# A third late expert, and four modulation units moved into the router's gap

## The chip, the core and the metric

The kernel runs on one core of a Trainium2 chip. The core has the engines TensorE (PE, with its weight loads PEld), VectorE (DVE), ScalarE (ACT), GpSimd (POOL) and SyncE (SP), each with a queue of its own that is worked off in order; SP, ACT and POOL issue the DMAs. Everything waits through semaphores. The metric is the time of one execution on the device, in microseconds (us).

## The reference

One inference step of a trunk of two layers, for 128 context tokens and 256 latent tokens (384 together, three blocks of 128), each of 1,024 values:

```python
for l in range(DEPTH):                                    # two layers
    sh1, sc1, g1, sh2, sc2, g2 = split(silu(cond) @ w_mod[l] + b_mod[l], 6)   # for c_ctx and for c
    h = modulate(rms_norm(y, norm1_g[l]), sh1, sc1)
    op = even_mixer(h, ...) if l % 2 == 0 else fourier_mix(h, w_fnet)
    y = y + g1 * op
    y = y + g2 * hier_moe(modulate(rms_norm(y, norm2_g[l]), sh2, sc2), ...)
y = rms_norm(y, final_norm_g)
```

`even_mixer` is a convolution module beside differential attention, with one input and one output projection. `fourier_mix` is a two-dimensional DFT over tokens and channels and a product with `w_fnet`. `hier_moe` routes each token to one of four groups and to two of its four experts, so to 2 of 16 experts, and adds their gated MLPs by weight: `silu(x @ w_gate) * (x @ w_up)`, then `@ w_down`, with 512 hidden values. All is float32.

## The kernel before

**Rings of weights.** Weights come in units of 1 MB (8 KB in each partition). Before an expert stage, units go through `raw`, a ring of six slots; the split of a unit into two parts for exact products takes six more slots, `H` and `L`. In the expert stage the twelve together are the ring `wring`. `PLAIN_BEFORE`, `PLAIN_N` and `spot` (lines 52 to 61) say where in the ring's order the plain units stand, the 48 units of `w_mod`, which need no split. SP issues all weight loads in one written order (lines 408 to 443); each load waits until the unit six places ahead (twelve in the expert stage) was used (`freed`, `expert_freed`). The order around the change: units 12 to 39, four units of `w_out_even`, the 96 units of layer 0's experts (six each: four for gate and up, two for down), units 40 to 45, the check for an overfull expert, units 46 and 47, four units of `w_fnet`, the experts of layer 1.

**Modulation units.** `plain(q, bank)` (line 701) multiplies one unit of `w_mod` with the two conditions in 8 matmuls on TensorE; four units make one row of a set, `rows(ci, bank)` (line 1171) copies it out of PSUM on ScalarE and stores it to `modx`, and `finish(m)` on GpSimd makes the set. Units 40 to 43 are the scale, 44 to 47 the gate, of the second half of layer 1. They run behind layer 0's expert stage (lines 1096 to 1099), their rows behind the squares (lines 1322, 1323).

**Router.** At the end of `project` (line 730) the last partial logits are computed (line 782), ScalarE copies them (line 1339), three matmuls gather them (lines 785 to 787), and `route` on VectorE (line 1391) finds experts, places and weights, in turns with two matmuls that count (lines 965, 966). GpSimd scatters the tokens to `xs` by expert (line 627), TensorE picks the rows of expert 0 itself (`x_picked`, line 977), and the rows of the others are gathered, three groups each (line 632), and transposed by VectorE (`x_transposed`, line 1774).

**Expert stage.** For each expert TensorE does `into_hidden` in two halves, then `out_of_hidden` of the expert before it; ScalarE applies SiLU and copies the result out (`y_rows`, line 1351), VectorE multiplies and transposes (`hidden`, line 1784), GpSimd scatters the rows to `ysl` (line 640). The last `LATE` = 2 experts (14 and 15) are not scattered: their rows stay in `yrow` and `yrow15`. For them the router leaves, for each token and late expert, its place and its weight in `wcol`; ScalarE stores these columns to `wcd` and, behind expert 0's copy, loads them back as rows `wrow` into every partition (lines 1371 to 1374). VectorE waits for them behind expert 1 and makes of them the matrices `share` (lines 1803 to 1807), zeroes `h` and goes on with expert 2, whose first step transposes the rows of expert 3.

**End of the stage.** GpSimd waits until all scatters landed and four buffers are zero, then gathers, for each block of tokens, the two rows of each token (`pairs`, lines 657 to 664). VectorE combines them by weight, times the gate, into `y` (lines 1820 to 1828). TensorE multiplies `share` with the late rows (`late`, line 1077): two blocks at once, the third when the first was added, since it takes the same PSUM banks. VectorE adds them (lines 1857 to 1861). Then come, for layer 1, ScalarE's squares, GpSimd's root, VectorE's normalization `norm(2)`, the splits of `w_fnet` (ACT `split`, DVE `rest`) and the DFT in two stages. `load_par(2)` loads shift and scale, `dftt` the DFT tables (lines 667 to 676).

Of the kernel before, what the change touches and what calls it, by code (L numbers as in the profile page):

```python
# [18 lines left out]
TOK = 384  # L19
# [32 lines left out]
PLAIN_BEFORE = (0, 6, 10, 62)  # L52
PLAIN_N = (8, 4, 28, 8)
PLAIN_0 = tuple(sum(PLAIN_N[:i]) for i in range(4))
# [9 lines left out]
def ring(g):  # L64

    return spot(g if g < WF else g - WF + 62)
# [8 lines left out]

def plain_ring(q):

    part = sum(q >= q0 for q0 in PLAIN_0) - 1
    return PLAIN_AT[part] + q - PLAIN_0[part]

# [14 lines left out]
LATE = 2  # L95
# [55 lines left out]
def build(nc, x_prompt, x_sample, cache_k, cache_v, c, c_ctx, w_mod, b_mod, norm1_g, norm2_g, w_in_even,  # L151
# [8 lines left out]
    with ctx:  # L160
# [55 lines left out]
        ga = place("ga", 1024, over=o_s + 12288)  # L216
        gb = place("gb", 1024, over=o_s + 16384)
        pairs = [(xg1[:], h[:, 1, :]), (h[:, 2, :], xg[:]), (ga[:], gb[:])]
        yrow15 = place("yrow15", 768, f32, [3, 256], over=o_th + 9216)
        share = place("share", LATE * GROUPS * TOK, f32, [LATE, GROUPS, TOK], over=o_tl)  # L220
# [3 lines left out]
        xTo = place("xTo", 1024, f32, [8, 128], over=o_s + 12288)  # L224
        hTo = place("hTo", 512, f32, [4, 128], over=o_s + 16384)
# [49 lines left out]
        wcd = nc.dram_tensor("wcd", [2, 12, 128], f32).ap()  # L275
# [41 lines left out]
        s_wcol, s_wrow, s_oc = sem("late_columns_then_pairs_zero"), sem("late_rows"), sem("late_added")  # L317
# [27 lines left out]
        def _(sp):  # L345
# [25 lines left out]
            def load_expert(l, e, at, u, i=None):  # L371
# [9 lines left out]
                sp.dma_start(wring[:, m % RING, :], expert_src(l, e, (0, 2, 1, 3, 4, 5)[u])).then_inc(s_raw[m % RING], 16)  # L381
# [73 lines left out]
        def overflow_pool(pool, l):  # L455
# [4 lines left out]
            with pool.If(cnt > CAP):  # L460
# [13 lines left out]
                for t in range(TB):  # L474
                    hold(pool, O["i"], 51 + t + 1)
                    for k, dst in enumerate(pairs[0]):
# [3 lines left out]
                            bounds_check=SLOTS - 1, oob_is_err=False).then_inc(O["g"], 16)  # L480


        @block.gpsimd
        def _(pool):
# [55 lines left out]
            for l in range(2):  # L540
# [117 lines left out]
                pool.wait_ge(s_wcol, 2 * l + 2)  # L658
# [7 lines left out]

                if l == 0:
# [4 lines left out]
                if l == 0:  # L672
                    pool.wait_ge(s_gu, 1)
# [10 lines left out]
        def _(pe):  # L684
# [45 lines left out]
            def project(g0, l):  # L730
# [79 lines left out]
            for l in range(2):  # L810
# [163 lines left out]
                def wait_load(m, i):  # L974
                    pe.wait_ge(s_raw[m % RING], count(16 * loads_seen(l, m), i, 8))
# [924 lines left out]
```

## Time and profile before

| | us |
|---|---|
| median of 3 runs | 1026.24 |
| lowest, highest | 1025.13, 1030.88 |
| the profiled execution | 1025.93 |
| its span on the core | 1024.1 |

The span is the time between the first and the last instruction that the profile shows; 1.8 us lie around it. Times in the rows below are counted from its start. A row of a timeline gives start, length, engine, line, operation, what is written and read, the shapes and the number of instructions, and in brackets how long the engine had been idle and what released it. Line 686 is the helper that records every matmul. `DMA wrow<-wcd` in the chain of waits is a stretch in which the chain waited for that transfer.

### The profile page before, as it was taken

What the parts mean: (1) busy time and instruction counts of PE and PEld (TensorE: products, weight loads), DVE (VectorE), ACT (ScalarE), POOL (GpSimd) and SP (SyncE); (2) the same over time, 40 slices, a digit from 0 to 9 for tenths busy, and PEclk for the clock granted to TensorE, in tenths of its full rate; (3) what the DMA queues carried; (4) which work ended last, traced back from release to release, by engine and by line L of the source; (5) the groups of instructions that cost most, each with busy time, mean ns of one, the idle gap of its engine ahead of it and who ended that gap; (6) DMA issues with size and microseconds to landing.
All of it is one profiled execution on the core that took longest, in us unless ns stands there. A gap on an engine that the chain in (4) does not pass through costs nothing.

```text
span 1024.1 us, 27156 instructions
## 1 busy us (share of the span) xinstructions
PE 885.5 (86%) x12106; PEld 667.0 (65%) x12106; DVE 411.8 (40%) x645; ACT 194.3 (19%) x389; POOL 324.7 (32%) x351
## 2 busy tenths in 40 slices
PE   4699977766959999999999577998799999999982
PEld 2599944446946767777777344696566777777762
DVE  1479979652273232122122652134623211211345
ACT  1454157341111001000010032122100100100101
POOL 3347824210015233433552112001324334344131
PEclk9899989967967999999999878998599999999996
DMA  9994649992177999999999798013689999999951
GB/s 358 323 353 141 231 147 376 405 381 115 42 295 275 400 415 414 417 416 413 416 408 411 290 308 317 1 42 155 261 326 410 413 412 418 415 413 416 414 193 62
DMA packets 82968, 317.89 MB, mean 310 GB/s; under 512 B 16203, under 2 KB 35039, under 8 KB 58192
## 3 DMA queue, kind: packets, MB, share of 16 engines
q1 hardware_dynamic: 59840, 272.12, 67.3%
q0 software_dynamic: 17408, 41.00, 11.0%
q10 hardware_dynamic: 5648, 3.75, 1.2%
q8 instruction: 53, 0.87, 0.3%
q14 instruction: 19, 0.16, 0.0%
HBM read 306.14 MB, written 22.71 MB: 321 GB/s over the span
## 4 chain that ended last, share of the span: by engine, by line
PE 71%; DMA 12%; DVE 8%; ACT 4%; issue 4%; POOL 1%; ACTq 1%; SPq 0%; DVEq 0%; POOLq 0%
PE ps L686 70%; DMA raw<-in_w_mod 2%; DMA wrow<-wcd 2%; DMA raw<-in_w_in_even 1%; DMA raw<-in_w_out_even 1%; DMA raw<-in_w_fnet 1%; DMA xg<-ysl,die 1%; DMA ysl<-yrow,stab 1%; DMA par<-modd 1%; DVE y L1828 1%; ACTq L1179 1%; PE ps L744 1%; DVE share L1806 1%; DMA h<-ysl,die 0%; DVE tmp L1598 0%
## 5 line engine op out<-in xcount | busy, mean ns | idle before, releaser
L686 PE MATMUL ps<-wring,xT 128*32 128x256 f32 x6144 | 342.6, 383 | 7.8 <-DVE xT L1781 3.3
L686 PEld LDWEIGHTS ps<-wring,xT 128*32 128x32 f32 x6144 | 239.4, 111 | 105.0 <-issue 8.2
L686 PE MATMUL ps<-wring,hT 128*32 128x256 f32 x3072 | 172.5, 379 | 1.9 <-issue 1.9
L640 POOL DMA_INDIRECT ysl<-yrow,stab x84 | 83.8, 998 | 257.8 <-ACT yrow L1355 240.4
L686 PEld LDWEIGHTS ps<-wring,hT 128*32 128x32 f32 x3072 | 120.8, 110 | 47.3 <-issue 2.8
L1788 DVE TENSOR_TENSOR hid<-ps,sg 128x384 f32<-128x384 f32 x32 | 17.7, 555 | 289.1 <-ACT sg L1349 289.1
L632 POOL DMA_INDIRECT xg<-xs,stab x90 | 91.8, 1020 | 35.4 <-issue 26.2
L686 PE MATMUL ps<-H,hTh 128*128 128x256 f32 x336 | 100.3, 299 | 0.0
L686 PE MATMUL ps<-H,hTl 128*128 128x256 f32 x336 | 98.2, 292 | 0.0
L686 PE MATMUL ps<-L,hTh 128*128 128x256 f32 x336 | 98.2, 292 | 0.0
L686 PE MATMUL ps<-raw,cS 128*32 128x256 f32 x768 | 55.4, 432 | 28.0 <-DMA raw<-in_w_mod 27.9
L1661 DVE SCALAR_TENSOR_TENSOR conv<-zpad,cw,conv 128x399 f32<-128x399 f32 x90 | 76.4, 900 | 0.4
L1349 ACT ACTIVATE sg<-ps 128x384 f32<-128x384 f32 x32 | 15.7, 490 | 315.8 <-PE ps L686 315.8
L1781 DVE STREAM_TRANSPOSE xT<-xg 128x768 f32<-128x768 f32 x30 | 47.9, 1596 | 65.0 <-DMA xg<-xs,stab 64.9
L686 PEld LDWEIGHTS ps<-H,hTh 128*128 128x128 f32 x336 | 67.9, 202 | 2.2 <-issue 2.1
L686 PEld LDWEIGHTS ps<-H,hTl 128*128 128x128 f32 x336 | 67.8, 202 | 0.0
L686 PEld LDWEIGHTS ps<-L,hTh 128*128 128x128 f32 x336 | 67.6, 201 | 0.0
L495 POOL TENSOR_SCALAR small<-small 128x3 f32<-128x3 f32 (+2 forms) x9 | 2.7, 297 | 183.3 <-DVE small L1765 145.9
L567 POOL TENSOR_TENSOR conv<-conv,prod 128x399 f32<-128x399 f32 x30 | 40.6, 1352 | 62.2 <-ACT prod L1237 59.3
L686 PEld LDWEIGHTS ps<-raw,cS 128*32 128x32 f32 x768 | 23.9, 120 | 52.5 <-DMA raw<-in_w_mod 22.8
L1355 ACT ACTIVATE yrow<-ps 128x768 f32<-128x768 f32 x32 | 25.9, 810 | 151.8 <-PE ps L686 151.8
L1528 DVE TENSOR_TENSOR L<-raw,H 128x2048 fp32r<-128x2048 f32 x18 | 43.7, 2433 | 26.2 <-ACT H L1134 26.2
(268 smaller groups left out, 906.0 us busy)
## 6 DMA issues: line engine op xcount, KB each, us to landing
wring<-in_w_gate_exp SPq DMA_DIRECT2D x64, 1024.0 KB, 12.5
wring<-in_w_up_exp SPq DMA_DIRECT2D x64, 1024.0 KB, 13.8
wring<-in_w_down_exp SPq DMA_DIRECT2D x64, 1024.0 KB, 16.9
raw<-in_w_mod SPq DMA_DIRECT2D x48, 1024.0 KB, 10.2
raw<-in_w_in_even SPq DMA_DIRECT2D x10, 1024.0 KB, 21.6
par<-modd POOLq DMA_DIRECT2D x10, 1024.0 KB, 12.5
raw<-in_w_out_even SPq DMA_DIRECT2D x4, 1024.0 KB, 13.0
raw<-in_w_fnet SPq DMA_DIRECT2D x4, 1024.0 KB, 13.0
```

What stands on the lines that cost most here:

```text
L567: nc.gpsimd.tensor_tensor(conv[:, 0, :], conv[:, 0, :], prod[:, tap % 2, :], ALU.add).then_inc(s_ptap, 1)
L632: pool.indirect_dma_start(out=xg3[e % 2][:, s, :], out_offset=None, in_=xs4, in_offset=bass.IndirectOffsetOnAxis(ap=stab[:, 16 * s + e:16 ...
L640: pool.indirect_dma_start(out=ysl4, out_offset=bass.IndirectOffsetOnAxis(ap=stab[:, 16 * s + e:16 * s + e + 1], axis=0), in_=yrow3[:, s, : ...
L686: return nc.tensor.matmul(out, a, b, start=start, stop=stop)
L744: last = nc.tensor.transpose(ps[:, bank, 128 * t:128 * t + 128], y[:, t, 128 * k:128 * k + 128], ident)
L1179: act.dma_start(modx[ci // 3, cond, D * (ci % 3):D * (ci % 3) + D].rearrange("(j n) -> j n", j=4), quads(mrow2[:, ci % 2, :], cond)).then_ ...
L1349: nc.scalar.activation(sg3, hid_ps[:, :, 0, :], ACT.Silu).then_inc(s_sg, 1)
L1355: nc.scalar.activation(yrow15[:] if e + 1 == NE else yrow3, ps[:, 5:8, 0:256], ACT.Copy).then_inc(s_yev, 1)
L1528: nc.vector.tensor_tensor(L[:, g % SPL, :], raw[:, ring(g) % RAW, :], H[:, g % SPL, :].bitcast(f32), ALU.subtract).then_inc(s_lo, 1)
L1661: ins = nc.vector.scalar_tensor_tensor(out=conv[:, cc, :], in0=src, scalar=cw[:, cc, tap:tap + 1], in1=conv[:, cc, :], op0=ALU.mult, op1=A ...
L1781: nc.vector.transpose(xT[:, e % 2, :, :].rearrange("p s (k n) -> p s k n", k=8), xg3[e % 2].rearrange("p s (n k) -> p s k n", k=8)).then_i ...
L1788: nc.vector.tensor_tensor(hid3, hid_ps[:, :, 1, :], sg3, ALU.mult).then_inc(s_hid, 1)
```

## The change

There are three late experts, 13 to 15. Expert 13 stays in `yrow`, 14 in the new `yrow14`, 15 in `yrow15`; `wcol`, `wcd`, `wrow` and `share` grow by half, and `wrow` now lies over `par`. The pair of the first block is gathered into `par[:, 0]` instead of the third block's into `ga`, `gb`; these zeros are written behind the `share` products instead of at the end of the stage. The loads that overwrite `par` wait until the first block is added, the load of the DFT tables until all three blocks are. The late matmuls run block by block, over three experts each.

Units 40 to 43 are loaded behind `w_out_even` and used on both sides of the matmuls that gather the logits; their row is copied behind the router's exponentials. Units 44 to 47 stay behind the expert stage, now loaded ahead of the overfull check. Since four units more stand ahead of layer 0's experts, the experts' slots turn by four: `slot(l, m)` replaces `m % RING`.

```diff
-PLAIN_BEFORE = (0, 6, 10, 62)
-PLAIN_N = (8, 4, 28, 8)
+PLAIN_BEFORE = (0, 6, 10, 14, 62)
+PLAIN_N = (8, 4, 28, 4, 4)
+def slot(l, m):
+    j = m % RING
+    return spot(STREAM[l] + j) % RAW if j < RAW else j
-LATE = 2
+LATE = 3
-        pairs = [(xg1[:], h[:, 1, :]), (h[:, 2, :], xg[:]), (ga[:], gb[:])]
+        pairs = [(par[:, 0, 0, :], par[:, 0, 1, :]), (xg1[:], h[:, 1, :]), (h[:, 2, :], xg[:])]
-        wrow = place("wrow", 4 * TOK, f32, [4, TOK], over=o_s + 12288)
+        wrow = place("wrow", 2 * LATE * TOK, f32, [2 * LATE, TOK], over=o_par)
...
                 load(ring(WOUT + j), wout[:, :, 256 * j:256 * j + 256], k=8)
+            mod_loads(40, 44)
...
                 if l == 0:
-                    mod_loads(40, 46)
+                    mod_loads(44, 48)
                 overflow_loads(l)
                 if l == 0:
-                    mod_loads(46, 48)
...
-                pool.wait_ge(s_wcol, 2 * l + 2)
+                pool.wait_ge(s_wcol, 3 * l + 2)
...
+                pool.wait_ge(s_wcol, 3 * l + 3)
                 if l == 0:
                     pool.wait_ge(s_mdone, 32)
                     load_par(2)
                 else:
                     pool.dma_start(par[:, 0, 0, :], final_norm_g.partition_broadcast(128)).then_inc(s_par, 16)
                 if l == 0:
-                    pool.wait_ge(s_gu, 1)
+                    pool.wait_ge(s_gu, 3)
                     pool.dma_start(dftt[:], dft).then_inc(s_dft, 16)
...
                 chunk_logits(3).then_inc(s_lgT, 1)
+                pe.wait_ge(s_yo, n0 + 4)
+                if l == 0:
+                    plain(40, 4)
+                    plain(41, 4)
                 pe.wait_ge(s_lgc, l + 1)
-                pe.wait_ge(s_yo, n0 + 4)
                 for t in range(TB):
                     last = mm(ps[:, 6, 20 * t:20 * t + 20], lgT[:, 128 * t:128 * t + 128], cst[:, C_SEL:C_SEL + 20], True, True)
                 last.then_inc(s_lg, 1)
+                if l == 0:
+                    plain(42, 4)
+                    plain(43, 4)
...
-                late(0, 0)
-                pe.wait_ge(s_yev, NE * (l + 1))
-                late(0, 1).then_inc(s_oc, 1)
-                late(1, 0)
-                late(1, 1).then_inc(s_oc, 1)
-                pe.wait_ge(s_gu, 3 * l + 1)
-                late(2, 0)
-                late(2, 1).then_inc(s_oc, 1)
+                for t in range(TB):
+                    if t == 2:
+                        pe.wait_ge(s_gu, 3 * l + 1)
+                    for e in range(LATE):
+                        if t == 0 and e == LATE - 1:
+                            pe.wait_ge(s_yev, NE * (l + 1))
+                        last = late(t, e)
+                    last.then_inc(s_oc, 1)
                 if l == 0:
                     pe.wait_ge(s_gu, 2)
-                    for q in range(40, 48):
-                        plain(q, 4 + q // 44)
+                    for q in range(44, 48):
+                        plain(q, 5)
...
-                    rows(7, 4)
...
                 nc.scalar.activation(rt[:, 303:306], rt[:, 300:303], ACT.Exp).then_inc(s_re, 1)
+                if l == 0:
+                    rows(7, 4)
...
-                    if (e or l) and e + 1 < NE:
+                    if (e or l) and e <= NE - LATE:
                         act.wait_ge(s_ysc, count(48 * ((NE - LATE) * l + e), i, 48))
...
-                        nc.vector.scalar_tensor_tensor(out=share[:, e, s, :], in0=wrow[:, e, :], scalar=cst[:, C_EU + s:C_EU + s + 1],
+                        nc.vector.scalar_tensor_tensor(out=shares[e][:, s, :], in0=wrow[:, e, :], scalar=cst[:, C_EU + s:C_EU + s + 1],
                                                        in1=wrow[:, LATE + e, :], op0=ALU.is_equal, op1=ALU.mult)
                 nc.vector.memset(h[:, 1:3, :], 0.0)
+                link(nc.vector.memset(rt[:, 718:719], 0.0))
+                nc.vector.memset(par[:, 0, :, :], 0.0)
...
-                for t in (xg1, xg, ga, gb):
+                for t in (xg1, xg):
                     last = nc.vector.memset(t[:], 0.0)
...
                     link(nc.vector.tensor_tensor(y[:, t, :], y[:, t, :], second, ALU.add))
+                    if t == 0:
+                        nc.vector.memset(rt[:, 718:719], 0.0).then_inc(s_wcol, 1)
```

## Rows read from the trace of the kernel before

**Rows 1.** The page: busy time, share of the span and instructions by engine.

```profile
PE 885.5 (86%) x12106; PEld 667.0 (65%) x12106; DVE 411.8 (40%) x645; ACT 194.3 (19%) x389; POOL 324.7 (32%) x351
```

**Rows 2.** Timeline, TensorE, expert 3 of layer 0: start, length, instructions, idle before and releaser.

```profile
361.49 10.57 PE L686 MATMUL ps<-wring,xT 128*32 128x256 f32 x192 [2.02 <-DVE xT L1781]
```

**Rows 3.** The chain of waits, in order of time: the late rows' load in both layers.

```profile
343.99 10.19 DMA wrow<-wcd
...
767.10 9.44 DMA wrow<-wcd
```

**Rows 4.** Timeline, VectorE, around that load in layer 0.

```profile
354.20 3.27 DVE L1806 SCALAR_TENSOR_TENSOR share<-wrow,cst 128x384 f32<-128x384 f32 x6 [13.37 <-DMA wrow<-wcd]
357.84 1.76 DVE L1808 MEMSET h<- 128x2048 f32 x1 [0.38 <-issue]
```

**Rows 5.** DMA queues and their packets, 343 to 356 us.

```profile
DMA packets 924, 5.31 MB, mean 409 GB/s; under 512 B 192, under 2 KB 192, under 8 KB 425
...
q10 hardware_dynamic: 144, 0.79, 14.9%
```

**Rows 6.** Timeline, TensorE, layer 0's router and first expert.

```profile
291.89 0.84 PE L686 MATMUL ps<-cst,lgT 128*128 128x20 f32 x6 [0.58 <-ACT lgT L1339]
...
301.49 11.80 PE L686 MATMUL ps<-oh,h 128*128 128x96 f32 x48 [2.13 <-DVE oh L1464]
314.25 12.67 PE L686 MATMUL ps<-wring,xT 128*32 128x256 f32 x192 [0.96 <-ACT xT L1364]
```

**Rows 7.** Windows: PE, PEld, DVE, ACT, POOL busy, granted clock, DMA share, GB/s.

```profile
304.00:312.00 8.00, 8.00 (x35) 8.00 (x35) 6.92 (x35) 0.00 (x0) 5.17 (x6) 0.50 0.58 229
```

**Rows 8.** Timelines, VectorE and (last row) GpSimd: expert 1's rows in layer 0.

```profile
322.00 1.65 DVE L1781 STREAM_TRANSPOSE xT<-xg 128x768 f32<-128x768 f32 x1 [9.81 <-DMA xg<-xs,stab]
327.52 0.56 DVE L1788 TENSOR_TENSOR hid<-ps,sg 128x384 f32<-128x384 f32 x1 [3.87 <-ACT sg L1349]
...
317.06 1.07 POOL L632 DMA_INDIRECT xg<-xs,stab  x1 [4.21 <-DMA xs<-h,di]
```

**Rows 9.** Timeline, TensorE, from the end of layer 0's experts into layer 1.

```profile
573.81 4.56 PE L686 MATMUL ps<-yrow,share 32*128 32x256 f32 x48 [3.74 <-issue]
...
588.79 4.25 PE L686 MATMUL ps<-yrow,share 32*128 32x256 f32 x48 [6.29 <-DVE y L1861]
592.97 5.39 PE L686 MATMUL ps<-raw,cS 128*32 128x256 f32 x96
...
620.20 5.03 PE L686 MATMUL ps<-dftt,h 128*128 128x256 f32 x7 [5.65 <-DVE P L1755]
```

**Rows 10.** Timeline, SyncE's queue, same stretch.

```profile
543.04 52.78 SPq L369 DMA_DIRECT2D raw<-in_w_mod  x8
595.87 13.24 SPq L369 DMA_DIRECT2D raw<-in_w_fnet  x4
```

**Rows 11.** Timeline, VectorE, same stretch.

```profile
570.35 0.75 DVE L1824 TENSOR_SCALAR xg<-xg,rt 128x1024 f32<-128x1024 f32 x1 [9.73 <-DMA h<-ysl,die]
...
583.47 1.22 DVE L1828 TENSOR_TENSOR y<-y,gb 128x1024 f32<-128x1024 f32 x1
...
594.37 1.23 DVE L1861 TENSOR_TENSOR y<-y,h 128x1024 f32<-128x1024 f32 x1
...
604.40 1.23 DVE L1577 TENSOR_TENSOR h<-h,par 128x1024 f32<-128x1024 f32 x1
...
617.09 2.29 DVE L1528 TENSOR_TENSOR L<-raw,H 128x2048 fp32r<-128x2048 f32 x1 [0.72 <-ACT H L1134]
```

**Rows 12.** Timeline, GpSimd, same stretch.

```profile
537.00 0.97 POOL L640 DMA_INDIRECT ysl<-yrow,stab  x1 [0.30 <-issue]
...
559.20 1.05 POOL L661 DMA_INDIRECT xg<-ysl,die  x1 [5.86 <-DMA ysl<-yrow,stab]
```

**Rows 13.** Timeline, TensorE, end of layer 1.

```profile
995.92 5.46 PE L686 MATMUL ps<-yrow,share 32*128 32x256 f32 x96 [3.47 <-issue]
1004.61 4.55 PE L686 MATMUL ps<-yrow,share 32*128 32x256 f32 x48 [3.22 <-DVE y L1861]
```

More of the change, by code:

```diff
@@ L49, in transfer @@
     return first_of(e) + u if u < 4 else first_of(e + 1) + u if e + 1 < NE else 6 * NE - 6 + u
-PLAIN_BEFORE = (0, 6, 10, 62)
-PLAIN_N = (8, 4, 28, 8)
-PLAIN_0 = tuple(sum(PLAIN_N[:i]) for i in range(4))
+PLAIN_BEFORE = (0, 6, 10, 14, 62)
+PLAIN_N = (8, 4, 28, 4, 4)
+PLAIN_0 = tuple(sum(PLAIN_N[:i]) for i in range(5))
 PLAIN_AT = tuple(g + q for g, q in zip(PLAIN_BEFORE, PLAIN_0))
@@ L215, in build @@
         junk = place("junk", 768, f32, [3, 256], over=o_s + 18432)
-        ga = place("ga", 1024, over=o_s + 12288)
-        gb = place("gb", 1024, over=o_s + 16384)
-        pairs = [(xg1[:], h[:, 1, :]), (h[:, 2, :], xg[:]), (ga[:], gb[:])]
+        pairs = [(par[:, 0, 0, :], par[:, 0, 1, :]), (xg1[:], h[:, 1, :]), (h[:, 2, :], xg[:])]
         yrow15 = place("yrow15", 768, f32, [3, 256], over=o_th + 9216)
-        share = place("share", LATE * GROUPS * TOK, f32, [LATE, GROUPS, TOK], over=o_tl)
-        wrow = place("wrow", 4 * TOK, f32, [4, TOK], over=o_s + 12288)
+        yrow14 = place("yrow14", 768, f32, [3, 256], over=o_tl + 9216)
+        shares = [place(f"share{e}", GROUPS * TOK, f32, [GROUPS, TOK], over=o)
+                  for e, o in enumerate((o_tl, o_tl + 4608, o_s + 16896))]
+        wrow = place("wrow", 2 * LATE * TOK, f32, [2 * LATE, TOK], over=o_par)
         oh = place("oh", 288, f32, [3, CAP], over=o_s + 12288)
         iota = place("iota", 128, over=o_s + 16384)
-        xTo = place("xTo", 1024, f32, [8, 128], over=o_s + 12288)
-        hTo = place("hTo", 512, f32, [4, 128], over=o_s + 16384)
+        xTo = place("xTo", 768, f32, [8, CAP], over=o_s + 12288)
+        hTo = place("hTo", 384, f32, [4, CAP], over=o_s + 15360)
         P = place("P", 3072, f32, [2, 2, 768], over=o_s)
@@ L974, in wait_load @@
                 def wait_load(m, i):
-                    pe.wait_ge(s_raw[m % RING], count(16 * loads_seen(l, m), i, 8))
+                    pe.wait_ge(s_raw[slot(l, m)], count(16 * loads_seen(l, m), i, 8))
                 def x_picked():
@@ L1077, in late @@
                 def late(t, e):
-                    rows = (yrow3, yrow15)[e]
+                    rows = (yrow3, yrow14, yrow15)[e]
                     for s in range(GROUPS):
@@ L1083, in late @@
                             g = slice(32 * j, 32 * j + 32)
-                            last = mm(late_ps[t][:, j, :], share[g, e, s, 128 * t:128 * t + 128], rows[g, s, :],
+                            last = mm(late_ps[t][:, j, :], shares[e][g, s, 128 * t:128 * t + 128], rows[g, s, :],
                                       e + s == 0, e + s == LATE + GROUPS - 2)
                     return last
-                late(0, 0)
-                pe.wait_ge(s_yev, NE * (l + 1))
-                late(0, 1).then_inc(s_oc, 1)
-                late(1, 0)
-                late(1, 1).then_inc(s_oc, 1)
-                pe.wait_ge(s_gu, 3 * l + 1)
-                late(2, 0)
-                late(2, 1).then_inc(s_oc, 1)
+                for t in range(TB):
[6 more added lines that the diff above has]
+                    last.then_inc(s_oc, 1)
                 if l == 0:
                     pe.wait_ge(s_gu, 2)
-                    for q in range(40, 48):
-                        plain(q, 4 + q // 44)
+                    for q in range(44, 48):
+                        plain(q, 5)
         def overflow_act(act, l):
@@ L1459, in route @@
             link(V.scalar_tensor_tensor(out=rank, in0=pos[:, :, 0:1], scalar=1.0, in1=sel[:, :, 0:1], op0=ALU.add, op1=ALU.mult))
-            col = wcol[:, 0, 0:12].rearrange("p (q t) -> p t q", q=4)
-            link(V.scalar_tensor_tensor(out=col[:, :, 0:2], in0=pos[:, :, NE - LATE:NE], scalar=1.0, in1=sel[:, :, NE - LATE:NE],
+            col = wcol[:, 0, 0:6 * LATE].rearrange("p (q t) -> p t q", q=2 * LATE)
+            link(V.scalar_tensor_tensor(out=col[:, :, 0:LATE], in0=pos[:, :, NE - LATE:NE], scalar=1.0, in1=sel[:, :, NE - LATE:NE],
                                         op0=ALU.add, op1=ALU.mult))
```

23 lines of the change are left out of this document (12 added, 11 removed).

## The prediction

> **What bounds the kernel now.** I read the page first: TensorE is busy for 86% of the span, VectorE for 40% [rows 1]. So the other engines' work costs time only where TensorE stands still for it, and the timelines say where. In the expert stage an expert takes TensorE 10.57 us for the way in and 5.39 us for the way out with nothing between; the only gap after the second expert is one of 2.02 us before expert 3, released by VectorE [rows 2]. The reader is to see there that whatever lengthens VectorE's work at that place moves the rest of the stage one for one. That work is: the load of the late rows `wrow` (10.19 us in layer 0, 9.44 us in layer 1 [rows 3]), six `share` products in 3.27 us, and a zero fill of 2,048 words in 1.76 us [rows 4]. The second place is the router of layer 0, a chain that TensorE and VectorE walk in turns [rows 6]. The third is the stretch from the last expert to layer 1: TensorE stands still, and the DFT's second product starts at 620.20, after a wait for VectorE [rows 9]; VectorE waited for ScalarE's split of a `w_fnet` unit [rows 11], whose loads were issued only from 595.87, behind eight modulation loads that took SyncE's queue from 543.04 on [rows 10].
>
> **The start of the expert stage (both layers).** Three more `share` products, by 3.27/6 each: +1.64 us. The zero fill of `par`, 2,048 words as in the fill of `h`, and one more chained wait (0.38 us before that fill): +2.14 us [rows 4]. Together 3.78 us, all before the transpose that releases expert 3, so all on the path. `wrow` grows from 6 to 9 KB in each partition, by half. No row has the longer load, so I bound it. Above: time in proportion, with all of the 10.19 us scaled, +5.1 us [rows 3]. Below: the 0.39 MB more at the 409 GB/s that the engines moved then, +0.96 us [rows 5]; less is excluded, since more bytes on a saturated resource don't arrive sooner. The nearer row is the queue's: 0.79 MB went in 144 packets [rows 5], which is close to one for each of the 128 partitions' rows, so longer rows should mean longer packets and not more turns. I take +1.5 us.
>
> The Trainium skill, "DMA: Bandwidth & Descriptors", section "Queues, rings and completion order", says that each DMA engine takes turns between its queues packet by packet. By that rule the load waits no more often than before and the term is near its lower end, which takes 0.5 us per layer off my sum; by shares in bytes it would be near the upper one, which adds 3.6.
>
> The gap grows from 2.02 to about 7.3 us, and then the clock matters. The late matmuls of one token block took 4.25 us after an idle 6.29 us [rows 9], while two blocks back to back took 5.46 us, 2.73 each [rows 13]; so resuming after such a gap lost 1.5 us. Nothing is the lower end; the upper is the 2.1 us that expert 0 lost (12.67 against 10.57 us [rows 2, 6]). I take +1.5. Per layer 3.78 + 1.5 + 1.5 = 6.8, for two layers **+13.6 us** (bounds 9.5 to 22).
>
> **The router of layer 0.** Units 40 and 41 now stand between the last partial logits and the three matmuls that gather them. Six units took 5.39 us [rows 9], 0.9 each at full clock; the 0.58 us wait for ScalarE's copy [rows 6] hides part: 1.8 − 0.58 = +1.2 us, and at half clock 3.6 − 0.58 = +3.0. I take 1.3. Units 42 and 43 (1.8 us, or 3.6) run while VectorE routes, and ScalarE's copy of the row with its two stores falls into its long wait before the picking ends: nothing, covered even at half clock, since 8.76 us, with one short group of matmuls in them, lie between the logits' end at 292.73 and the picking at 301.49 [rows 6]. The four loads of 1 MB for these units take the raw slots that the expert stage's first loads had. SyncE's queue is in order, so ten expert loads, 10.5 MB, now follow from about 292.5 as the units free their slots; near 410 GB/s they run until about 318. The six scatters of `x` (3.1 MB) and the gathers of expert 1 fall into that time, where the DMA engines were 58% busy with 229 GB/s [rows 7]. The wait of 4.21 us for the scatters becomes longer [rows 8]: with half the rate, 7.6 us of traffic takes 15, so up to +8 us; nothing, if the engines serve GpSimd's queue first. I take +5, and +2 for the gathers (0 to 3.5). VectorE had 3.87 us to spare between the transpose of these rows and the product it must make next [rows 8]. So 1.3 + 7 − 3.9 = **+4.4 us** (bounds 1.2 to 10.6).
>
> **From the experts to layer 1.** With expert 13 late, the last scatter is expert 12's, whose third part was issued at 537.00; before, the gathers waited 5.86 us behind expert 13's and began at 559.20 [rows 12]. Now they begin near 544 and end about 15 us sooner. VectorE's combining took from 570.35 to 584.7 with waits [rows 11]; now it follows the last expert's product and is done near 575. It gives little by itself: TensorE's late matmuls come next, still from 573.81 [rows 9], 1.5 times as many: 3 × 4.1 = 12.3 us at full clock (2.73 × 1.5), plus 2.8 for the half clock and the issue gap they begin with, so to about 589; then two additions to 591.4. Before, the last addition ended at 595.6 [rows 11]: −4.2 us. `load_par(2)` now waits for the first combination, about 565, when the six gathers that it stood behind were just issued before [rows 12]; the DFT table waits for the last addition instead of the first, about 592, and has ten microseconds until the normalized rows are ready.
>
> Of the eight modulation loads four are left, so `w_fnet`'s first two loads go out behind expert 15's first half instead of at 595.87, and the third when unit 44 is used, near 590. The splits no longer wait for them. Late next is VectorE: the normalization, which before ended at 605.6 [rows 11], ends near 602 (ten microseconds after the last addition, as before, and a little more since GpSimd issues the table's load ahead of the root), then three rests of 2.29 us and the copies into `P`, under one, so 609.8 instead of 620.20. I give back 0.5 for the table: **−9.9 us** (bounds −6, if the late matmuls run at half clock, to −12).
>
> **The end of layer 1.** Before, two thirds of the late matmuls ran at once, and the last waited 3.22 us for an addition and took 4.55 us, until 1009.16 [rows 13]. Now 995.92 + 12.3 = 1008.2: **−0.9 us** (−1.5 to +1.5). The final gain's load waits for the first combination, which comes earlier than the gathers' end did: nothing.
>
> Sum: 13.6 + 4.4 − 9.9 − 0.9 = +7.2 us. The profiled execution took 1025.93 us (span 1024.1), 0.3 below the median of the runs, so 1033.1; I forecast **1033 us**.
>
> **Rivals.**
> First, the stall is cheap: `wrow` at its lower bound, the clock held, no crowding of the scatters. Then 2 × 4.74 + 1.2 − 9.9 − 0.9 = −0.1, no change, **1026 us**. For it speaks the packet count [rows 5]; against it the 7 us gap and the ten loads.
> Second, faster: the added units keep TensorE's clock up. Picking expert 0's rows took 11.80 us at a granted 0.50, the 1.2 GHz level, and expert 0's way in 12.67 us [rows 6, 7]. At 2.4 GHz the picking would take 5.9 and the way in 10.57, −8.0 us on top of the first rival: **1018 us**. It decides if the picking runs at a granted clock near 1. Against it: at 304 to 312 us TensorE was busy all of the 8 us and the clock stayed at 0.50 [rows 7], and the units end some five microseconds before the picking.
> The Trainium skill, "TensorE: Matmul & The Clock Gate", section "What's actually happening", says the clock is throttled by default and activity releases it; by that alone the added units should help, and the busy picking should have helped itself, which the trace does not bear out.
> Third, crowding: `wrow` grows in proportion, the scatters get half the rate, the clock falls at each gap, and the earlier gathers compete with the last weights, so that the gain shrinks to 8: 22 + 9 − 8 = +23, **1048 us**.
> That units 40 to 43 are not there in time is excluded: their slots come free when units 38 and 39 and the first projection units are used, far before 291.
>
> **Numbers.** Forecast 0.47, first rival 0.28, second 0.13, third 0.12. About 0.5% (5 us) is what a measurement of this kernel tells from no change. The forecast's own spread, 1028 to 1038, holds some 1031 as well: of its 0.47 I give 0.06 to no change, and of the first rival 0.04 to slower and 0.02 to faster. Faster 0.15, same 0.28, slower 0.57. The range leaves out most of the second and third rivals: 1021 to 1042.
>
> **What would show it.** Right: TensorE's gap before expert 3 near 7 us in both layers, with a half-clock start behind it; nine `share` products and two fills; `wrow` landing 11 to 12 us after its issue; expert 1 of layer 0 starting about 4 us later; the DFT's second product about 50 − 10 = 40 us after the last expert. Wrong: a gap below 5 us, or scatters in layer 0 that land as soon as before, or a picking at full clock.

## The result and the profile after

The changed kernel takes 1042.79 us (median of 4 runs, 1039.22 to 1044.43), the kernel before, beside it, 1027.09 us (4 runs): a ratio of 1.0144, 95% interval 1.0103 to 1.0184. It is slower by some 15.7 us where 7 were forecast. The time is 0.8 us above the upper end of the range, 1042; the difference of 15.7 is just within the 15.8 us between that end and the 1026.24 that the kernel before had then. The profiled execution took 1043.29 us, with a span of 1041.5 us: 17.4 us more than the span before.

This table cuts the two spans at the same instructions of TensorE (starts of the groups of matmuls in the two timelines, each stretch from the row above; all in us).

| stretch | before | after | difference | forecast |
|---|---|---|---|---|
| start to layer 0's last partial logits | 288.54 | 284.44 | −4.1 | 0 |
| to the picking of expert 0's rows | 12.95 | 14.45 | +1.5 | +1.3 |
| to the way in of expert 1 | 26.69 | 38.86 | +12.2 | +3.1 |
| to the way in of expert 3 | 33.31 | 40.67 | +7.4 | +6.8 with the next |
| to the way out of expert 15 | 203.19 | 205.77 | +2.6 | |
| to the DFT's second product | 55.52 | 45.61 | −9.9 | −9.9 |
| to the picking in layer 1 | 104.27 | 101.46 | −2.8 | 0 |
| to the way in of expert 1 | 26.82 | 28.05 | +1.2 | 0 |
| to the way in of expert 3 | 32.58 | 40.29 | +7.7 | +6.8 with the next |
| to the way out of expert 15 | 203.19 | 205.11 | +1.9 | |
| to the end | 37.04 | 36.79 | −0.25 | −0.9 |

The page's first part hardly changes [rows 1]: TensorE has 14 us more of busy time, from 144 more records of matmuls and from more of them at half clock.

```profile
PE 899.8 (86%) x12250; PEld 631.4 (61%) x12250; DVE 413.9 (40%) x653; ACT 194.1 (19%) x389; POOL 318.3 (31%) x345
```

Then TensorE's timeline from the router to expert 3 of layer 0, which answers to [rows 2, 6].

```profile
289.26 0.84 PE L694 MATMUL ps<-cst,lgT 128*128 128x20 f32 x6
290.04 1.93 PE L694 MATMUL ps<-raw,cS 128*32 128x256 f32 x32
...
298.89 11.78 PE L694 MATMUL ps<-oh,h 128*128 128x96 f32 x48 [2.14 <-DVE oh L1479]
311.63 12.41 PE L694 MATMUL ps<-wring,xT 128*32 128x256 f32 x192 [0.96 <-ACT xT L1379]
337.75 12.99 PE L694 MATMUL ps<-wring,xT 128*32 128x256 f32 x192 [13.71 <-DVE xT L1796]
...
378.42 13.13 PE L694 MATMUL ps<-wring,xT 128*32 128x256 f32 x192 [6.96 <-DVE xT L1796]
```

Two gaps stand in it. Before expert 1 there are 13.71 us where before there were 1.26; before expert 3 there are 6.96 where there were 2.02. Behind each gap the way in takes 13.0 or 13.1 us instead of 10.57: TensorE begins again at half clock. The windows show it behind the first gap (last three columns: granted clock, DMA share, GB/s).

```profile
337.70:340.00 2.30, 2.25 (x24) 1.30 (x28) 2.30 (x2) 0.00 (x0) 1.72 (x2) 0.50 0.16 45
...
344.00:350.70 6.70, 6.70 (x132) 4.21 (x124) 0.00 (x0) 0.00 (x0) 0.00 (x0) 1.00 0.60 210
```

Behind the second gap the granted clock was 0.50 from 378.4 to 382.4 us and 1.00 from 384.4 on; in the kernel before, both ways in had 1.00. The picking took 11.78 us, as before. The window that answers to [rows 7] shows the clock at 0.50 again, and the DMA engines full where they had been 58% busy.

```profile
304.00:312.00 8.00, 7.04 (x32) 6.63 (x35) 4.84 (x25) 1.28 (x3) 4.91 (x5) 0.50 1.01 395
```

Why expert 1 came late is seen on GpSimd, whose timeline answers to the last of [rows 8]: the first and the last scatter, and the first gather behind them.

```profile
302.71 1.11 POOL L634 DMA_INDIRECT xs<-h,di  x1 [16.13 <-DVE di L1495]
...
309.28 0.97 POOL L634 DMA_INDIRECT xs<-h,di  x1 [0.30 <-issue]
329.23 1.07 POOL L639 DMA_INDIRECT xg<-xs,stab  x1 [18.97 <-DMA xs<-h,di]
```

The gather waited 18.97 us for the scatters (4.21 before). The DMA queues in 302 to 330 us (packets, MB, share of the 16 engines' time; then a kind of issue with its median time to landing):

```profile
q1 hardware_dynamic: 1154, 8.41, 73.0%
q0 software_dynamic: 864, 3.15, 27.6%
...
xs<-h,di POOLq DMA_INDIRECT x6, 15.1
```

q1 carries SyncE's expert loads, q0 GpSimd's scatters. SyncE's timeline shows ten expert loads issued between 288.50 and 295.3; the DMA engines worked them off beside the scatters, which had 3.15 MB to move. What the scatters got while both queues had work is seen in 310 to 314 us:

```profile
q1 hardware_dynamic: 150, 1.10, 65.7%
q0 software_dynamic: 151, 0.55, 34.2%
```

There were as many packets of one queue as of the other (156 and 154 in 314 to 318 us), and q1's are twice as long. A scatter landed in 15.1 us; in the same view of the kernel before, with 2.70 MB in q1, it was 3.9.

The stall before expert 3, from the chain of waits; it answers to [rows 3, 4].

```profile
355.99 11.27 DMA wrow<-wcd
...
367.28 4.85 DVE share L1821 x9
372.13 0.38 issue
372.51 1.76 DVE h L1823
...
374.80 1.74 DVE par L1825
```

And the DMA queues in 355.5 to 368 us; the last row is the load itself [rows 5].

```profile
DMA packets 773, 4.86 MB, mean 389 GB/s; under 512 B 161, under 2 KB 161, under 8 KB 233
...
q10 hardware_dynamic: 144, 1.18, 29.1%
```

The load is 1.18 MB in 144 packets, as many as there were for 0.79 MB: the packets grew, not their number.

The gain, in TensorE's timeline of the end of layer 0; it answers to [rows 9]. Below it, from the same view, is the end of layer 1 [rows 13].

```profile
584.19 5.39 PE L694 MATMUL ps<-wring,hT 128*32 128x256 f32 x96 [0.97 <-issue]
595.33 13.58 PE L694 MATMUL ps<-yrow,share 32*128 32x256 f32 x216 [5.76 <-issue]
608.84 3.66 PE L694 MATMUL ps<-raw,cS 128*32 128x256 f32 x64
622.17 6.45 PE L694 MATMUL ps<-dftt,h 128*128 128x256 f32 x12 [9.67 <-DVE h L1592]
629.80 4.57 PE L694 MATMUL ps<-dftt,h 128*128 128x256 f32 x12 [1.17 <-ACT P L1342]
...
1010.56 1.57 PE L694 MATMUL ps<-yrow,share 32*128 32x256 f32 x23 [0.47 <-issue]
1014.14 12.42 PE L694 MATMUL ps<-yrow,share 32*128 32x256 f32 x193 [2.01 <-issue]
```

In layer 0 all late matmuls now run in one go, and the DFT's second product waits 1.17 us instead of 5.65. It also runs at full clock, 4.57 us (granted 1.00 in 629.8 to 634.2 us); before, at 0.50 in 620.2 to 624.0 us, the step behind it began 7.13 us after its start. That is most of the −2.8 us of the next stretch. What led there, on SyncE's queue [rows 10]:

```profile
562.55 7.94 SPq L375 DMA_DIRECT2D raw<-in_w_mod  x4
572.91 23.30 SPq L375 DMA_DIRECT2D raw<-in_w_fnet  x2
```

on GpSimd [rows 12]:

```profile
563.82 1.04 POOL L668 DMA_INDIRECT par<-ysl,die  x1 [6.35 <-DMA ysl<-yrow,stab]
```

and on VectorE [rows 11]:

```profile
610.25 1.23 DVE L1880 TENSOR_TENSOR y<-y,h 128x1024 f32<-128x1024 f32 x1
...
622.04 6.68 DVE L1543 TENSOR_TENSOR L<-raw,H 128x2048 fp32r<-128x2048 f32 x3
```

The loads of `w_fnet` go out 11.3 us ahead of expert 15's way out instead of 31.2 behind it, the gathers begin 20.4 ahead instead of 5.5, and the three rests follow the normalization without a wait.

### The profile page after: what moved, and what is told of

Its sections match the earlier page's. It is cut to its first block, busy times and chain, and to the rows that moved or that the text cites. A ratio compares the mean times of both kernels' runs of the same rounds, so it can differ in the third digit from the quotient of the medians.

```text
span 1041.5 us, 27436 instructions
## 1 busy us (share of the span) xinstructions
PE 899.8 (86%) x12250; PEld 631.4 (61%) x12250; DVE 413.9 (40%) x653; ACT 194.1 (19%) x389; POOL 318.3 (31%) x345
## 4 chain that ended last, share of the span: by engine, by line
PE 72%; DMA 10%; DVE 7%; issue 4%; ACT 3%; POOL 2%; ACTq 1%; SPq 0%; DVEq 0%; POOLq 0%
PE ps L694 71%; DMA xs<-h,di 2%; DMA wrow<-wcd 2%; DMA raw<-in_w_in_even 1%; DMA raw<-in_w_mod 1%; DVE share L1821 1%; DMA par<-modd 1%; DMA xg<-xs,stab 1%; POOL xs L634 1%; DMA modd<-mset 1%; DMA mgain<-in_norm_g 1%; DVE xT L1796 1%; POOL small L503 1%; ACTq L1193 1%; PE ps L752 1%
## 5 line engine op out<-in xcount | busy, mean ns | idle before, releaser
L694 PE MATMUL ps<-wring,xT 128*32 128x256 f32 x6144 | 350.4, 389 | 32.4 <-DVE xT L1796 30.5
L694 PEld LDWEIGHTS ps<-wring,xT 128*32 128x32 f32 x6144 | 212.4, 113 | 164.9 <-DVE xT L1796 32.3
L647 POOL DMA_INDIRECT ysl<-yrow,stab x78 | 78.2, 1003 | 241.7 <-ACT yrow L1370 217.1
L694 PEld LDWEIGHTS ps<-wring,hT 128*32 128x32 f32 x3072 | 105.4, 110 | 62.8 <-issue 2.9
L1364 ACT ACTIVATE sg<-ps 128x384 f32<-128x384 f32 x32 | 15.7, 491 | 348.6 <-PE ps L694 348.6
L694 PE MATMUL ps<-raw,cS 128*32 128x256 f32 x768 | 58.9, 446 | 19.9 <-DMA raw<-in_w_mod 19.9
## 6 DMA issues: line engine op xcount, KB each, us to landing
raw<-in_w_mod SPq DMA_DIRECT2D x48, 1024.0 KB, 11.3
raw<-in_w_in_even SPq DMA_DIRECT2D x10, 1024.0 KB, 26.6
```

The lines of the kernel that those rows point to most:

```text
L647: pool.indirect_dma_start(out=ysl4, out_offset=bass.IndirectOffsetOnAxis(ap=stab[:, 16 * s + e:16 * s + e + 1], axis=0), in_=yrow3[:, s, : ...
L694: return nc.tensor.matmul(out, a, b, start=start, stop=stop)
L1364: nc.scalar.activation(sg3, hid_ps[:, :, 0, :], ACT.Silu).then_inc(s_sg, 1)
```

## The experiments

The theory after reading the two traces (theory T): two separate losses, the scatters crowded out by the expert loads and the stall before expert 3, outweigh the gains behind the experts. The rivals are named with each run. Each run's kernel before was run beside it, with medians from 1025.6 to 1026.3 us. The one beside the changed kernel had 1027.09, so a difference to the changed kernel holds to about 1 us.

**The two parts of the change alone.** The first kernel has the units moved and two late experts; the second has three late experts and all units where they were. The first against the kernel before:

```diff
-PLAIN_N = (8, 4, 28, 8)
+PLAIN_N = (8, 4, 28, 4, 4)
+                if l == 0:
+                    plain(40, 4)
+                    plain(41, 4)
                 pe.wait_ge(s_lgc, l + 1)
...
-                    for q in range(40, 48):
-                        plain(q, 4 + q // 44)
+                    for q in range(44, 48):
+                        plain(q, 5)
```

The loads, the slots and the copy of the row go with them; the second kernel is the changed one with the same lines taken back.

Expected of the first:

> Two late experts as before, with only the units 40 to 43 in the router's gap and 44 to 47 behind the expert stage. Theory T (the ten expert loads issued ahead of the six scatters crowd them in layer 0): expert 1's rows still come about 19 us after the gather's issue, expert 0 to expert 1 takes 24 to 27 us (13.9 before, 26.1 after), the early part up to the chunk logits is 4 us shorter as in the changed kernel, and about half of the 9.9 us behind the expert stage is kept; in all +4 to +9 us over the kernel before. Rival R (the third late expert alone causes the loss, the delay of the scatters comes with its larger traffic): expert 0 to expert 1 at 14 to 17 us and in all 2 to 8 us under the kernel before.

Expected of the second:

> Three late experts, all units where they were before. Theory T: expert 0 to expert 1 of layer 0 back at 14 to 15 us, no gain of 4 us ahead of the chunk logits, the stretch from expert 1 to expert 3 longer by 7 to 8 us in either layer as in the changed kernel, about 4 to 5 us gained behind the expert stage; in all +8 to +12 us over the kernel before. Rival R: the whole loss stays, +15 us or more, and expert 1's rows come late here too.

Measured: units alone 1028.3 us, ratio 1.0016 (0.9995 to 1.0037), no change; three late experts alone 1039.81 us, ratio 1.0134 (1.0099 to 1.017). The two differences, +2.1 and +13.6 us, add to the +15.7 of the whole change. From TensorE's timeline, the units alone:

```profile
339.08 13.20 PE L692 MATMUL ps<-wring,xT 128*32 128x256 f32 x192 [13.36 <-DVE xT L1794]
...
374.92 10.57 PE L692 MATMUL ps<-wring,xT 128*32 128x256 f32 x192 [1.92 <-DVE xT L1794]
...
625.00 4.56 PE L692 MATMUL ps<-dftt,h 128*128 128x256 f32 x12 [1.18 <-ACT P L1340]
```

and the third late expert alone:

```profile
329.57 10.57 PE L694 MATMUL ps<-wring,xT 128*32 128x256 f32 x192 [1.26 <-issue]
...
368.24 12.05 PE L694 MATMUL ps<-wring,xT 128*32 128x256 f32 x192 [7.38 <-DVE xT L1789]
```

Each gap belongs to one part: the one before expert 1 to the units (25.83 us from expert 0 to expert 1, 14.07 without them), the one before expert 3 to the third late expert. The gains belong mostly to the units: the stretch from expert 15 to the DFT's second product is 46.88 us with them alone and 53.29 with the late expert alone, against 55.52. My guess that they share this gain by halves was wrong, and both sums missed: +2.1 us lies under the 4 to 9 expected of the first kernel, +13.6 over the 8 to 12 of the second.

**Why the scatters are late.** The changed kernel; SyncE waits for the six scatters before layer 0's seventh expert load.

```diff
                     sp.wait_ge(s_unit, (WF, END)[l])
+                    if l == 0 and m == 6:
+                        sp.wait_ge(s_xsc, 96)
```

> The changed kernel, where SyncE's queue holds back layer 0's expert loads from the seventh on until the six scatters have landed. Theory T: the scatters land in about 5 us instead of 15, VectorE's wait for expert 1's rows falls from 26 to about 10 us, the way in of expert 1 starts 11 to 13 us earlier; in all 10 to 14 us under the changed kernel (1029 to 1033 us). Rival R: the scatters are slow for another reason (their own descriptors, GpSimd's queue) and the weights held back come late to the experts after; the time stays within 3 us of the changed kernel's or rises.

Measured: 1031.14 us, 11.6 under the changed kernel (ratio to the kernel before 1.0051, 1.0025 to 1.0076). GpSimd's first gather and expert 1 on TensorE, from the two timelines:

```profile
322.73 1.07 POOL L641 DMA_INDIRECT xg<-xs,stab  x1 [5.62 <-DMA xs<-h,di]
```

```profile
334.70 10.57 PE L696 MATMUL ps<-wring,xT 128*32 128x256 f32 x192 [3.58 <-DVE xT L1798]
```

The wait falls from 18.97 to 5.62 us, a scatter lands in 5.0 instead of 15.1 us, and the way in of expert 1 runs at full clock. So it is the loads, and neither the scatters' own descriptors nor GpSimd's queue. VectorE's wait for the rows was 16.16 us, not the 10 expected: the loads held back are let go all at once, and the gathers then stand among them. From the first gather to the transposed rows it took 9.9 us here, and 5.8 in a run below that holds the loads until the gather.

**What ends the stall before expert 3.** The changed kernel; ScalarE starts the load of the late rows ahead of expert 1's copies. The same was done with the kernel before, and with three late experts and no unit moved.

```diff
-                expert(1)
                 act.wait_ge(s_wrow, 80 * l + 64)
                 act.dma_start(wrow[:], wcd[l].rearrange("(q t) p -> q (t p)", q=2 * LATE).partition_broadcast(128)).then_inc(s_wrow, 16)
+                expert(1)
```

The changed kernel with this edit:

> The changed kernel, where ScalarE waits for the weight table and starts the load of the late experts' rows ahead of expert 1's copies and not behind them. Theory T (the load of the weight rows is what ends the wait before expert 3, so its issue time decides): VectorE's wait before the shares falls from 14.5 to under 5 us, the gap of TensorE before expert 3 shrinks by 6 to 8 us in either layer, in all 8 to 15 us under the changed kernel (1028 to 1035 us). Rival S (shares, the clearing of the buffers and the fill on VectorE are the length of that gap, or the load, now beside the gather, lands no earlier): under 4 us gained.

The kernel before with it:

> The kernel before, with the weight rows loaded ahead of expert 1's copies. Theory T: only the gaps of 2.02 and 1.29 us before expert 3 go, 2 to 4 us under the kernel before; the stall was small there because the load and shares of two experts were nearly covered. Rival S (the earlier load delays the gather or the weights): no gain or a loss.

Three late experts, no unit moved, with it:

> Three late experts, all units where they were, the weight rows loaded ahead of expert 1's copies. Theory T (nearly the whole 13.6 us that the third late expert costs by itself is the stall before expert 3): the stall goes in both layers, 7.6 and 7.2 us by the traces, 1023 to 1028 us, within 3 us of the kernel before with the same remedy (1022.8). Rival (the third expert costs elsewhere too, in the gathers of layer 1 and in three experts' adds): 1030 us or more.

Measured: 1027.79 us (15.0 under the changed kernel), 1022.83 (ratio 0.9958, 0.9936 to 0.9979) and 1026.18 (1.0012, 0.9982 to 1.0043). In the changed kernel with the edit, first TensorE's timeline (expert 1, expert 3), then VectorE's shares:

```profile
340.90 13.14 PE L694 MATMUL ps<-wring,xT 128*32 128x256 f32 x192 [13.53 <-DVE xT L1796]
...
374.57 10.55 PE L694 MATMUL ps<-wring,xT 128*32 128x256 f32 x192
```

```profile
356.05 4.81 DVE L1821 SCALAR_TENSOR_TENSOR share<-wrow,cst 128x384 f32<-128x384 f32 x9
361.23 1.76 DVE L1823 MEMSET h<- 128x2048 f32 x1 [0.38 <-issue]
```

No gap is left before expert 3, though the nine shares and both fills take as long as they did: they start 15.2 us behind expert 1's way in instead of 29.5, and expert 2's matmuls cover them. So the load's issue time is what the stall hangs on; rival S falls. Three late experts alone with the edit come 13.6 us down, to the kernel before; against that kernel with the same edit they are 3.4 us longer by the medians.

**Both remedies.** First the two edits together in the changed kernel; then with two late experts and the units moved.

> The changed kernel with both remedies: SyncE holds back layer 0's expert loads from the seventh on until the six scatters have landed, and the weight rows are loaded ahead of expert 1's copies. Theory T (two separate waits on the path, late scatters and the stall before expert 3, which add up): the gains found alone, 11.6 and 15.0 us, add to 24 to 27 us, so 1016 to 1019 us, 1 per cent under the kernel before. Rival S (they overlap, a part of each was the same half-clock time, or the load now beside the gather lengthens it): 17 to 21 us, 1022 to 1026 us.

> Two late experts, the units moved, and both remedies. Theory T: the units' move is worth 8.6 us behind the expert stage once the scatters are held clear, less 1.5 for the units in the router and 2 to 3 for the rest of the scatters' delay; with the gaps before expert 3 gone 1013 to 1019 us. Against the run with three late experts and both remedies it tells what the third late expert is worth by itself: by the traces 1 to 3 us for three, so this one 1 to 3 us slower. Rival: the third expert is worth nothing, both the same within 1 us.

Measured: 1021.52 us (0.9946, 0.9919 to 0.9973) and 1018.44 (0.9917, 0.9884 to 0.9951). The first is 21.3 us under the changed kernel, and not the 26.6 that the gains add to: theory T missed here. Rival S has the size but not the main reason. Nor is two late experts the slower, as expected: by the medians it is 3 us shorter, by the intervals the two can't be told apart. From expert 3 to expert 15's way out the run with three late experts took 211.4 us, where the rows early alone took 203.2. Most of that is in TensorE's waits in 340 to 560 us (us in total, times, longest):

```profile
PE ps L696 <- DMA wring<-in_w_up_exp: 6.5, 7, 1.8
```

This wait is in the list of neither the kernel before nor the changed kernel. The DMA engines moved 413 GB/s through the expert stage of the kernel before (window 340 to 560 us). An expert's six units, 6.29 MB, take 15.2 us at that rate, and TensorE uses them in 15.5. With TensorE's stalls gone, what the DMA engines leave undone while SyncE holds its loads comes back as waits for weights. Two runs move the hold: one holds later, from the ninth load, but until expert 1's rows are gathered; one holds from the ninth until the scatters, with two late experts.

```diff
+                    if l == 0 and m == 8:
+                        sp.wait_ge(s_xg[1], 48)
```

```diff
+                    if l == 0 and m == 8:
+                        sp.wait_ge(s_xsc, 96)
```

> As the run with both remedies, but SyncE holds the loads back from the ninth on, and until expert 1's rows are gathered, not only scattered. Theory T (the burst of weight loads released at the scatters' landing slows the gather of expert 1's rows, first gather to transposed rows 9.9 us there and 4.9 us in the kernel before): that time falls to 5 or 6 us, expert 1 starts 2 to 4 us earlier, and the whole is 1 to 4 us under that run. Rival W (the weights released late are then what TensorE waits for): the gap before expert 1's products or expert 2 grows and the time is the same or up to 5 us longer.

> Two late experts, the units moved, the rows early, and the loads held back from the ninth on instead of the seventh. Theory W (with the stalls gone the weight stream itself is what TensorE waits for in the second half of layer 0's experts, so two loads more ahead of the hold are worth their time on the DMA engines): the waits for weights there, some 7 us in all, shrink by 3 to 5 us, the scatters come 1 to 3 us later, 1 to 4 us under the run held from the seventh (1018.4). Rival T2 (the scatters' delay is paid in full): the same or up to 4 us longer.

Measured: 1025.83 us (1.0003, 0.9978 to 1.0029) and 1015.08 (0.9922, 0.9891 to 0.9952). The first: expert 1 on TensorE, and the waits for weights.

```profile
325.45 10.57 PE L696 MATMUL ps<-wring,xT 128*32 128x256 f32 x192 [1.26 <-issue]
```

```profile
PE ps L696 <- DMA wring<-in_w_up_exp: 9.5, 13, 1.8
```

The second, the same:

```profile
329.10 10.57 PE L694 MATMUL ps<-wring,xT 128*32 128x256 f32 x192 [3.81 <-DVE xT L1796]
```

```profile
PE ps L694 <- DMA wring<-in_w_up_exp: 1.3, 1, 1.3
```

The first brings expert 1 as early as in the kernel before, and pays it back in thirteen waits of at most 1.8 us: rival W. The second has two loads more in hand; it waits 1.3 us in all where the run held from the seventh waited 3.8, and its gap before expert 1 is no longer than there (3.88 us). The 3 us between their medians are as theory W has it, but the ratios (0.9922 and 0.9917) don't tell them apart.

**What a third late expert is worth then.** The same with three late experts:

> The changed kernel (three late experts) with the rows early and the loads held back from the ninth on; against the run with two late experts and the same (1015.1 us) it tells what the third late expert is worth once its stall and the crowding are gone. Theory T (it takes 2.2 us off the stretch behind layer 0's experts and pays 1 to 2.5 us in layer 1's gathers and 1.5 us at the end, where three experts' products run at half clock): 1014 to 1019 us, 0 to 4 us longer than with two. Rival: with nothing in its way it pays as meant, 2 to 4 us under the run with two, 1011 to 1013 us.

Measured: 1014.77 us (0.9901, 0.9866 to 0.9936) against 1015.08 (0.9922) with two. The intervals overlap almost wholly; neither the 2 us gain of the rival nor a loss can be told. The half clock expected at the end did not come: there the three experts' last 193 records took 10.73 us, against 12.42 in the changed kernel. The whole is 28 us under the changed kernel, about the 26.6 that the two gains add to, with two loads more in hand; the hold from the ninth load was not run by itself. Both runs beat the kernel before by 0.8 to 1%; what is gained there is the remedies' and the units' gain, not the third expert's.

**The 4 us ahead of the router.** In the table the first stretch is 4.1 us shorter, though nothing in it was to change. VectorE's copy `mc` and GpSimd's broadcast `par<-modd` (KB each, median time to landing, in 215 to 240 us) in the kernel before:

```profile
238.52 0.21 DVE L1586 COPY mc<-ps 128x48 f32<-128x48 f32 x1 [9.44 <-issue]
```

```profile
par<-modd POOLq DMA_DIRECT2D x2, 1024.0 KB, 15.6
```

and in the changed kernel:

```profile
234.51 0.21 DVE L1601 COPY mc<-ps 128x48 f32<-128x48 f32 x1 [5.14 <-issue]
```

```profile
par<-modd POOLq DMA_DIRECT2D x2, 1024.0 KB, 12.3
```

Beside the broadcast, SyncE's queue holds five expert loads before (8 KB in a row) and four modulation loads and one expert load after (a unit of `w_mod` is 1 MB in more and shorter packets: q1 moved 7.24 MB in 3228 packets there, against 6.91 MB in 2391 before). So the kernel before was run with those five loads in halves.

```diff
+                if l == 0 and i is None and m < 5:
+                    sp.dma_start(wring[:, m, 0:UNIT // 2], src[:, 0:UNIT // 2]).then_inc(s_half, 16)
+                    sp.dma_start(wring[:, m, UNIT // 2:], src[:, UNIT // 2:]).then_inc(s_raw[m], 16)
+                    return
```

> The kernel before, where layer 0's first five expert loads are each issued as two halves, so that a packet is 4 KB and not 8 KB, the bytes and their place in the queue being the same. Theory P (the broadcast on GpSimd's queue is slowed by the size of the packets that it takes turns with): VectorE's wait ahead of the copy mc falls from 9.4 to 5 us as in every kernel with the units moved, 3 to 5 us under the kernel before. Rival B (it is the bytes ahead of it, or when they are issued): the wait stays at 8.5 to 9.5 us, the time within 2 us.

Measured, the same two rows:

```profile
233.71 0.21 DVE L1594 COPY mc<-ps 128x48 f32<-128x48 f32 x1 [4.77 <-issue]
```

```profile
par<-modd POOLq DMA_DIRECT2D x2, 1024.0 KB, 12.1
```

The wait falls as theory P has it, with the same bytes at the same place (q1 moved 7.03 MB in 3228 packets). The whole time, 1021.74 us (ratio 0.9982, 0.9948 to 1.0015), can't be told from no change: the profiled starts of the last partial logits lie between 283.35 and 294.51 us over all kernels of the study, so this stretch varies by more than the 4 us. The wait itself doesn't: 9.4 to 9.6 us in the four kernels with five whole expert loads there, 4.8 to 5.1 in the ten others.

## Why the prediction was right or wrong

**Slower, for the reason given, but too small.** The sign came out because the stall before expert 3 is on the path in both layers, as forecast. Rival one (the cheap stall) fails by it. Rival two (the picking at full clock) fails by the 11.78 us of the picking. Rival three named the crowding, with shares in bytes and half the rate; the crowding was worse than that, but the gain did not shrink, and the load of the rows did not grow in proportion. (By its own sum that rival is 1049 us, not 1048.)

That the total was not further off is in part luck. By the spans it was 10.2 us too low: the router 11.7, the start of the expert stage 2.0, the end of layer 1 0.65 and the gathers of layer 1 2.8, less 6.9 us of gains that were not forecast, 4.1 ahead of the router and 2.8 in the DFT.

**The step that failed: the router of layer 0, "I take +5, and +2 for the gathers ... = +4.4 us (bounds 1.2 to 10.6)".** The scatters' wait grew by 14.76 us and expert 1 started 12.2 us later on top of the 1.5 for the units; with the half clock of its way in (12.99 against 10.57 us) the router and its aftermath cost 16.1. What failed is the size of the slowing: I took "half the rate" as the upper end, and while both queues had work the scatters had 34.2% of the engines' time, about a third. At a third the 7.6 us of traffic takes 23, so +15. SyncE's packets are twice as long as the scatters' (8.41 MB in 1154 packets, 7.3 KB each; 3.15 MB in 864, 3.6 KB each), and where the queues took even turns, 150 packets to 151, the shorter ones moved half the bytes. The rule that I cited for the late rows, "DMA: Bandwidth & Descriptors", section "Queues, rings and completion order" of the Trainium skill, that an engine takes turns packet by packet, bears here, and I had not applied it where it mattered. The packet counts agree with it, as far as the packets that the profile counts are those of the rule; so do the 144 packets of the longer load of the rows and the loads in halves. I had also set VectorE's spare 3.87 us against the delay, which is right, and put no clock loss for the idle time into the sum, which is not: it was 2.4 us.

**The start of the expert stage, forecast 6.8 per layer.** Measured 7.5 in layer 0 (gap 2.02 to 6.96, +4.9, and 2.6 of half clock behind it) and 8.0 in layer 1 (1.29 to 7.43, +6.1, and 1.9). The terms: three shares 4.85 − 3.27 = +1.58 (forecast 1.64); the fill with its waits, 372.51 + 1.76 = 374.27 to 376.54, +2.27 (2.14); the load 9 KB long 10.60 to 11.74 us in six profiled loads, mean 11.37, against 10.07 in six of 6 KB (9.44 to 11.05): +1.3 (1.5, near the lower end, as taken). The half clock was short by 0.4 to 1.1.

**From the experts to layer 1, forecast −9.9.** Measured −9.9. Counted from the start of expert 15's way out (19.5 us later here), the steps came where they were put: gathers −20.4 (forecast −20.7), late matmuls' last addition +27.3 (+26.7), rests done +44.5 (+44.2). Two errors cancel in the middle one: the late matmuls began 11.1 us behind that start and not 9.1, and took 13.6 us and not 15.1. And I stopped at the product's start: it runs at full clock once it need not wait, another 2.8 us by the table (3.2 in the units alone). **The end of layer 1**, −0.9, measured −0.25: the matmuls of three experts did not run in one go at full clock. Behind the first 23 records TensorE waited 2.01 us, and the other 193 took 12.42 us, at a granted 0.50 in 1016 to 1018 us and 1.00 from 1020 on; in the third late expert alone, at 1.00 throughout, the same 193 took 10.84.

**Not foreseen at all:** the −4.1 us ahead of the router, most of it the 4.3 us of `mc`; and +1.2 us with 1.6 of half clock in layer 1's gathers, where GpSimd stood 6.09 us ahead of the first gather instead of 4.36, and TensorE 2.34 ahead of expert 1 instead of 1.26. It belongs to the third late expert: this last gap is 1.74 to 5.23 us in the eight kernels with three, and 1.26 in the six with two. Why was not tried.

## What to carry to other kernels

When a change lets a queue run further ahead, look at what small, urgent transfers share the engines with it, and count packets on either side: the queue with longer packets takes the larger part. A stall that grows with a load is mended first by issuing the load sooner, since the arithmetic behind it may then be covered whole. Holding back bulk loads for an urgent transfer pays only as far as the stream has slack: here 6.29 MB in 15.2 us against 15.5 of matmuls, so that two loads more in hand cut the waits for weights from 6.5 to 2.3 us.

## What the runs showed of the hardware

Cutting the same 5 MB of loads from 8 KB to 4 KB rows let a broadcast on another queue land in 12.1 instead of 15.6 us. Scatters beside a full queue of 1 MB loads landed in 15.1 us, without it in 3.9 to 5.0; while both queues had work, each moved as many packets as the other, 7.3 KB long in one and 3.6 in the other. And the length of a gap did not decide by itself whether TensorE lost time to the half clock behind it: behind 2.50, 3.58 and 3.81 us of idle time the way in of expert 1 took 10.57 us, behind 2.34, 3.75 and 3.88 us in other runs 12.1 to 12.3; behind 6.28 us and more the way in of expert 1 or 3 took 12.0 to 13.3 each time. Nor was the clock always low at the start. Behind the 3.88 us it was granted at 1.00 in 330.2 to 331.2 us, at 0.50 in 332.2 to 334.2, with TensorE busy, and at 1.00 from 335.2 on; behind the 3.81 us it stayed at 1.00. What decides it was not tried.
